# Cutting the fp32 weight rows into 4 KB pieces and respacing the casts that go to DRAM, in an eight-core two-layer encoder kernel

### What does this kernel compute?

```python
# x (2, 8192, 1024) f32; layer 0 mixes by a gated short convolution, layer 1 by chunked attention
for i in range(2):
    sh_m, sc_m, g_m, sh_f, sc_f, g_f = split(silu(c) @ ada_w[i] + ada_b[i])      # adaLN
    h = modulate(rms_norm(x, norm_gains[i, 0]), sh_m, sc_m)
    h = short_conv_mixer(h, ...) if i == 0 else chunked_rel_attention(h, ...)
    x = x + g_m * rms_norm(h, norm_gains[i, 1])
    h = modulate(rms_norm(x, norm_gains[i, 2]), sh_f, sc_f)
    h = (silu(h @ w_gate) * (h @ w_up)) @ w_down                                  # D_FF = 2816
    x = x + g_f * rms_norm(h, norm_gains[i, 3])
```

### What does the change do?

Each row of a weight unit is stored as up to four pieces of 1,024 fp32 values (4 KB) with 16 unused values behind each, and every cast, to SBUF and to DRAM, names the pieces as a dimension of their own. The casts to DRAM are placed at other items: before, five in each of tiles 1 to 3 of layer 0's FFN (every 4 column blocks) and ten in the first heads (every 4 steps); after, four in each of the three tiles (every 5 column blocks), nine in the first heads (every 6 or 8 steps) and four in the second heads (every 8 steps).

```diff
+PIECE, GUARD = 1024, 16
-        self.wunits = self.dram_in("wunits", [len(UNITS), 128, KC * 512])
+        self.wunits = self.dram_in("wunits", [len(UNITS), 128, 4, PIECE + GUARD])
...
+        def pieces(ap):
+            return ap.rearrange("p (a b) -> p a b", b=PIECE)
+
         def cast(key):
...
-            e.dma_start(out=to, in_=self.wunits[UNIT_AT[name], :, 0:nk * width]).then_inc(
+            e.dma_start(out=pieces(to), in_=self.wunits[UNIT_AT[name], :, 0:nk * width // PIECE, 0:PIECE]).then_inc(
                 self.w_cast[s].sem, self.w_cast[s].add(key))
 
         def second(i, at):
...
-            e.dma_start(out=self.wbf[i, :, 0:nk * width], in_=self.wunits[UNIT_AT[name], :, 0:nk * width]).then_inc(sem.sem, sem.add(name))
+            e.dma_start(out=pieces(self.wbf[i, :, 0:nk * width]), in_=self.wunits[UNIT_AT[name], :, 0:nk * width // PIECE, 0:PIECE]).then_inc(sem.sem, sem.add(name))
...
         for i in range(len(SECOND)):
-            at = ("g", ("ffn0", 1 + i // 5), 1 + 4 * (i % 5)) if i < 15 else ("S", 1, 4 * (i - 15))
+            if i < 12:
+                at = ("g", ("ffn0", 1 + i // 4), 1 + 5 * (i % 4))
+            elif i < 21:
+                at = ("S", 1, 2 * (7 * (i - 12) // 2))
+            else:
+                at = ("S", 2, 8 * (i - 21))
             work.append((AT[at], 3, i, lambda i, at=at: second(i, at), i))
```

More of the change, by code:

```diff
@@ L1530, in _weight_units @@
 def _weight_units(ada_w, conv_w_in, conv_w_out, attn_w_qkv, attn_w_out, ffn_w_gate_up, ffn_w_down):
-    out = np.zeros((len(UNITS), 128, KC * 512), dtype=np.float32)
+    out = np.zeros((len(UNITS), 128, 4, PIECE + GUARD), dtype=np.float32)
     def put(name, *columns):
@@ L1536, in put @@
         w = np.concatenate([c.reshape(nk, 128, -1) for c in columns], axis=2)
-        out[UNIT_AT[name], :, :nk * width] = w.transpose(1, 0, 2).reshape(128, nk * width)
+        out[UNIT_AT[name], :, :nk * width // PIECE, :PIECE] = w.transpose(1, 0, 2).reshape(128, nk * width // PIECE, PIECE)
     for name in UNITS:
```

### What did one profiled run look like?

The page is one execution under the profiler, slowest core; times in us unless marked ns, Lnnn a source line. Parts: engine busy times, 40 slices in busy tenths (PEclk is TensorE's granted clock), DMA queues, the critical chain, the costliest instruction groups (busy, mean ns, idle before and its releaser), DMA issues.

```text
span 2016.5 us, 30549 instructions; the slowest of 8 cores (1997.4 to 2016.5 us)
## 1 busy us (share of the span) xinstructions
PE 1878.8 (93%) x12224; PEld 938.0 (47%) x12224; DVE 970.8 (48%) x1884; ACT 814.8 (40%) x1575; POOL 180.6 (9%) x393
## 2 busy tenths in 40 slices
PE   0899999989989999999997999999999999999998
PEld 0444444434444444444453454555555554555443
DVE  0356666532423324321564444774567655875432
ACT  2345545322222222235453434555455545453411
POOL 2011112100101101000000001000100002000200
PEclk9999999989999999999998999999999999999999
DMA  9985977943898978945799265453484346532841
GB/s 204 178 184 147 187 178 166 199 105 95 162 185 209 168 206 153 202 175 205 140 173 221 100 214 211 159 172 107 154 292 177 110 169 237 207 130 100 277 184 61
DMA packets 69941, 348.15 MB, mean 173 GB/s; under 512 B 8772, under 2 KB 8774, under 8 KB 49224
## 3 DMA queue, kind: packets, MB, share of 16 engines
q1 hardware_dynamic: 59336, 269.65, 39.2%
q0 software_dynamic: 10464, 76.55, 26.2%
HBM read 367.67 MB, written 80.74 MB: 222 GB/s over the span
## 4 chain that ended last, share of the span: by engine, by line
PE 82%; DMA 11%; DVE 2%; ACT 2%; issue 1%; another core or an unknown queue 0%; SPq 0%; POOL 0%; DVEq 0%; ACTq 0%; POOLq 0%
PE ps L754 45%; PE ps L788 22%; DMA x<-wunits 8%; PE ps L809 3%; PE ps L833 3%; PE ps L845 3%; DMA slot<-wunits 2%; DMA bias<-bias_t 2%; PE ps L860 2%; ACT hT L948 1%; PE ps L747 1%; PE ps L716 1%; PE ps L835 1%; DVE z L1220 1%; DVE PT L1228 0%
## 5 line engine op out<-in xcount | busy, mean ns | idle before, releaser
L754 PE MATMUL ps<-hT,slot 128*128 128x512 bf16 x4704 | 1070.6, 383 | 17.1 <-ACT hT L948 9.8
L754 PEld LDWEIGHTS ps<-hT,slot 128*128 128x128 bf16 x4704 | 447.0, 99 | 545.4 <-issue 31.7
L788 PE MATMUL ps<-slot,act 128*128 128x512 bf16 x1904 | 441.1, 387 | 8.1 <-DVE act L1134 3.0
L1007 ACT ACTIVATE P<-z,stats 128x640 bf16<-128x640 f32 x256 | 212.0, 828 | 356.7 <-DVE stats L1220 300.4
L788 PEld LDWEIGHTS ps<-slot,act 128*128 128x128 bf16 x1904 | 183.3, 99 | 224.5 <-issue 20.3
L1189 DVE TENSOR_TENSOR tres<-ps,G 128x512 f32<-128x512 f32 x144 | 99.6, 692 | 291.8 <-ACT junk L978 256.0
L988 ACT ACTIVATE th<-ps 128x512 f32<-128x512 f32 x198 | 116.7, 589 | 303.4 <-PE ps L754 303.4
L1220 DVE CUSTOM_DVE_ANT_0 z<-ps,bias 128x640 f32<-128x640 f32 x256 | 209.3, 818 | 61.3 <-PE ps L833 22.4
L1141 DVE SCALAR_TENSOR_TENSOR th<-th,ps 128x512 f32<-128x512 f32 x198 | 135.8, 686 | 204.1 <-ACT th L988 203.9
L978 ACT ACTIVATE junk<-ps 128x512 bf16<-128x512 f32 x144 | 85.8, 596 | 254.2 <-PE ps L788 251.4
L1228 DVE COPY PT<-ps 128x640 bf16<-128x640 bf16 x256 | 124.7, 487 | 113.6 <-PE ps L845 113.2
(11 more groups left out here) (75 smaller groups left out, 1074.6 us busy)
## 6 DMA issues: line engine op xcount, KB each, us to landing
slot<-wbf SPq DMA_DIRECT2D x111, 1024.0 KB, 6.5
x<-x SPq DMA_DIRECT2D x141, 512.0 KB, 5.4
slot<-wunits POOLq DMA_DIRECT2D x29, 1024.0 KB, 23.8
wbf<-wunits POOLq DMA_DIRECT2D x23, 1024.0 KB, 16.8
bias<-bias_t SPq DMA_DIRECT2D x64, 320.0 KB, 4.5
wbf<-slot SPq DMA_DIRECT2D x15, 1024.0 KB, 49.6
x<-xa SPq DMA_DIRECT2D x28, 512.0 KB, 9.9
x<-wunits POOLq DMA_DIRECT2D x24, 512.0 KB, 13.3
```

What stands on the lines that cost most here:

```text
L754: ins = e.matmul(ps[:, bank, :], lhsT=W[:, kc, c0:c0 + 128], rhs=self.hT[:, kc, :], start=(kc == 0), stop=(kc == KC - 1))
L788: ins = e.matmul(ps[:, bank, :], lhsT=lhsT, rhs=W[:, j - j0, :], start=(j == 0), stop=(j == last - 1))
L1007: e.activation(out=self.P[:, i % 3, :], in_=self.z[:, i % 2, :], func=AF.Exp, bias=self.st(96 + i % 3), scale=-1.0, accum_out=self.st(104 ...
```

### How long did it take before?

| | us |
|---|---|
| three timed runs | 2026.08 median, 2023.11 to 2312.13 |
| profiled execution, its own time | 2018.27 |
| span of its slowest core | 2016.5 |
| spans of the eight cores | 1997.4 to 2016.5 |

### Did it help?

New time over old: 1.0148, so slower.

| | before | after |
|---|---|---|
| undisturbed timed runs, us | 2023.11, 2025.98, 2026.08 | 2051.86, 2056.80 |
| ratio, with its 95% interval | | 1.0148 [1.0119, 1.0176] |
| span of the slowest core, us | 2016.5 | 2055.0 |
| spans of the eight cores, us | 1997.4 to 2016.5 | 2016.8 to 2055.0 |
| wait for layer 1's adaLN casts, a core, us | 20.3 to 29.0, median 25.1 | 40.9 to 79.0, median 66.5 |

What follows compares the result with a forecast made beforehand. TensorE was taken to bound the kernel, busy 1878.8 of 2016.5 us, so only its waits and clock could be won. Sum: 2026 - 14 (bias wait) - 6 (clock) + 3 (start) = 2009, rounded to 2008 us, range 1986 to 2034.

Steps and rivals of the forecast that it cites:

- the adaLN waits "at 20 to 30 after, net nothing": Layer 0's FFN: TensorE's 25.3 us wait for layer 1's adaLN casts was put at 20 to 30 us after, net nothing.
- The bias wait, "about 14 us, and a few more": First heads: the wait behind a late bias goes, about 14 us, plus 5 to 8 us from a higher granted clock.
- Fewer casts a tile "offset this": Layer 0's FFN: four casts to DRAM a tile for five offset the cast queue's yielding to copies of kept weights.
- The start, "up to 5 us": Start, first adaLN units: bound by bytes, which stay; four times the packets may cost up to 5 us, 3 in the sum.
- The rival that was written down: Burst of 39 casts to SBUF: descriptors block GpSimd or cast queue, adaLN waits double, about 2080 us; slower by over 2%: 0.09.

### Why was the prediction wrong?

The change has two parts. One stores each fp32 weight row of up to 16 KB as pieces of 4 KB, so that GpSimd's cast DMAs run in packets a quarter the size; the other places the 25 casts to DRAM further apart. Forecast were 2008 us, 0.9% faster, with a range of 1986 to 2034; the kernel took 2051.86 and 2056.80 us against 2023.11 to 2026.08, a ratio of 1.0148 [1.0119, 1.0176].

The main cause of the loss is that the smaller packets give the cast queue less of the DMA engines' time while SyncE's queue is full, and it is the cast queue for which TensorE waits in layer 0's FFN. In 520 to 566 us, when layer 0's FFN weights are copied to DRAM, the cast queue had 74.8% of the engines before and 33.3% after; in 540 to 560 us the packets of the two queues came one for one, 193 beside 194 before and 548 beside 552 after. The wait of TensorE for the casts of layer 1's adaLN weights rose from 25.1 to 66.5 us (medians of the cores). With the pieces alone and the casts at their old places the kernel took 1.016 of the time before; with the new places alone and rows whole, 0.983; with the copies cut into small packets as well, 1.0015. In the list below, the 24 adaLN products of layer 1 serve as milestones in layer 0's FFN: up to the 5th lie the start, the convolution and most of tile 0, and the 24th stands near the end of tile 3.

- **The failed step: the adaLN waits "at 20 to 30 after, net nothing".** The mechanism was named (the cast queue yields to the copies) and then priced at nothing, because fewer casts a tile were to offset it. Measured were 40.9 to 79.0 us a core. An estimate from the DMA rows of the kernel before shows that it had a price. A cast to DRAM (8 packets on each of 16 engines) and the adaLN cast behind it (8 of half the length) hold an engine 8 x 0.81 + 8 x 0.40 = 9.7 us if cutting costs no engine time (0.81 us is the cast packet's mean time over the whole span; half of it for the half row is an estimate). Whole, the 16 packets let 16 of SyncE's queue in between; cut into 32 + 16, they let 48 in. At 0.4 us for a copy's 8 KB packet (an estimate from the 0.21 us of SyncE's mean packet of 4.5 KB) the pair takes 9.7 + 6.4 = 16.1 us whole and 9.7 + 19.2 = 28.9 us cut, if copies are always queued. It has about 22.4 us: the cast to DRAM is issued at 526.4 us, and the adaLN product would come at 548.8, 17.7 us behind the one before. So the first fits and the second is 6.5 us late. Measured pairs are longer. With the new places, those of tiles 1 and 2 that made TensorE wait took 24 us with whole rows (waits of 1.3 and 1.9 us) and 38 to 41 us with pieces (waits of 15.2 to 18.3 us). So the estimate has the direction and less than half of the size.
- **The copies' landing** showed the state of the queue before the change: a median of 54.7 us in tile 1, so SyncE's queue was seldom empty there. It was in the profile and not used.
- **The bias wait, "about 14 us, and a few more" for the clock, in all 20.** Right in kind, and near in size: from the 24th adaLN product to the end the kernel became 24.9 us faster on the slowest core and 18.7 us in the medians of the eight cores. The wait of 14.1 us went, and the granted clock was 0.91 in 1000 to 1100 us before and 1.00 in 1063 to 1163 us after, the same distance behind the 24th product. Both parts of the change do this alone (the same stretch is 24.9 us shorter with pieces alone and 22.7 with the new places alone), so together they bring it once.
- **Fewer casts a tile "offset this".** They are worth something, but only on whole rows: with the new places alone the adaLN waits fell to 15.2 us (median of the cores), and the stretch from the 5th to the 24th product became 14.6 us shorter. With pieces in place the new places bought nothing that the runs can show (a ratio of 1.0148 with them, 1.016 without).
- **The start, "up to 5 us", 3 in the sum.** The wait for the first adaLN units rose by 2.7 us, and up to the 5th adaLN product of layer 1 the kernel lost 13.0 us in all. Losses of 8.7 to 13.0 us appear in every kernel with pieces, also where the copies are gone, and of 2.1 where rows are whole. The cast queue did not lose its share here: in 340 to 413 us, in a burst of casts to SBUF, it had 80.7% of the engines before and 81.9% after, but it moved 9.88 MB before and 8.67 MB after. So in this burst the pieces cost engine time. Whether this is all of the loss at the start was not separated.
- **The rival that was written down** gave 2080 us from four times the descriptors blocking GpSimd or the queue. The waits came, the reason was another: with the copies cut to 256 columns and the pieces left, no adaLN product waited in tiles 1 and 2 on any core, and the kernel took 1995.12 us. A smaller cost of the pieces is left at the start without the copies (8.7 us up to the 5th product on the slowest core); whether the number of descriptors has a part in it, no run shows.

The Trainium skill, page "DMA: Bandwidth & Descriptors", section "Queues, rings and completion order", says that each DMA engine goes round the queue rows that have work, packet by packet. By that rule the traces agree where both queues have work: in 540 to 560 us 193 packets of the cast queue went beside 194 of the other before (whole rows), 548 beside 552 after, and 909 beside 925 with the copies in small packets too. The shares of time followed the length of the packets: 70.7%, 36.4% and 76.1% for the cast queue.

### What carries over to other kernels?

Here, where two queues kept the DMA engines nearly full, the length of their packets set each queue's share, and cutting one queue's rows handed its time to the other. Before cutting, ask in each stage which of the two an engine waits for; in layer 0's FFN that was the one that needed the longer packets. When a change has two parts that remove the same wait, time each alone: here one was worth 1.7% alone, the other cost 1.6% alone, and both together cost 1.5%.

### What was not expected of the hardware?

- The turns went one for one even with packets of very different length: in 540 to 560 us 193 cast packets, which held an engine 1.17 us each in the mean, went beside 194 packets of 0.30 us. SyncE's queue was slowed by this: an activation block of 512 KB, which stands in it behind the copies, landed in 61.3 us (median of three in 520 to 566 us) before and in 13.2 us after.
- Cutting rows of 16 KB into 4 KB did not make the casts cost more engine time over the run: the cast queue's packets took 26.2% of 16 engines' span of 2016.5 us before and 25.5% of 2055.0 us after, with 3.7 times the packets. In the burst of casts in 340 to 413 us they did cost more: 80.7% of the engines for 9.88 MB before, 81.9% for 8.67 MB after. GpSimd's issue of one cast grew from 0.56 to 0.73 us for the adaLN units.
- A wait of TensorE cost more than its length here. From the 5th to the 24th adaLN product the waits grew by 44.1 us and the stretch by 50.3, while the granted clock of 467 to 890 us fell from 0.98 to 0.92. Behind the 24th, the stretch became 24.9 us shorter when a wait of 14.1 us went; with the pieces alone, where the trace has all records, 7.9 of these 24.9 us are shorter busy time of the same 7,667 matmuls (1096.8 to 1088.9 us).
